# GpSimd taken out of the expert sum and of most of the front, a ring of 10 gathered rows, and the interleaving set per stage

## The edit

- `RING` is 10 rather than 8, so a slot fetches rows 2s+8 and 2s+9. The buffers y_pool and gf_row are gone, and a few front buffers are moved or share memory.
- Nothing of the expert sum is GpSimd's. `owner` reads the mix from the stage that the front has reached at the row's slot (`MIXES`; `CALM` in the stages it doesn't name; `None` for the tail).
- `reached` follows a table, `PACE`, in which every stage gets a share of the slots between the old marks (`SHARES`).
- The level masks, the rotary products and the merge sum run on VectorE; a mask is issued one level ahead of the subtraction.
- `keys_first` of a unit moves into the slot before, so that all choices are done one slot earlier.
- The final gain is loaded for each tile into the tile's h2 buffer when its last dot is done (`final_gain`), the squares of the tile's end go to y_dve, and waits follow from that.

```diff
-RING = 8
+RING = 10
+SHARES = {"qy": (76, 29), "norm": 12, "proj": 105, "att": 120, "datt": 35, "el": 35, "ch": 250, "dec": 110,
+          "out": 15, "merge": 110, "op": 45}
+def pace():
+    out = [(0.0, READY), (0.6, READY + 10)]
+    slot = 0.6
+    for q in range(1, NBK):
+        names = [n for n, _ in LENGTHS if q == NBK - 1 or n not in ("datt", "dec")]
+        total = sum(sum(SHARES[n]) if n == "qy" else SHARES[n] for n in names)
+        end = 104.0 + 122.0 * (q - 1)
+        per = (end - slot) / total
+        slot += per * SHARES["qy"][0]
+        for n in names:
+            out.append((slot, START[q][n]))
+            slot += per * (SHARES["qy"][1] if n == "qy" else SHARES[n])
+        out.append((end, START[q]["qy"] + HEAD_QY))
+        slot = end
+    out.append((slot + 20, END + 1))
+    return out
...
 def reached(slot):
-    marks = [(0.0, READY), (0.6, READY + 10)]
-    for q in range(1, NBK):
-        marks.append((104.0 + 122.0 * (q - 1), START[q]["qy"] + 23))
-    marks.append((marks[-1][0] + 20, END + 1))
-    for (s0, p0), (s1, p1) in zip(marks, marks[1:]):
+    for (s0, p0), (s1, p1) in zip(PACE, PACE[1:]):
...
+MIXES = {"proj": "pe dve pe dve pe dve pe dve", "merge": "pe dve dve pe dve dve pe dve",
+         "op": "pe dve pe dve pe dve pe dve", "qy": "pe dve pe dve pe dve pe dve",
+         "ch": "pe dve pe pe dve pe pe dve", "dec": "pe pe dve pe pe dve pe pe", None: "pe pe dve pe pe pe dve pe"}
+CALM = "pe pe pe pe pe pe dve pe"
 def owner(kk):
...
-    if u < 46:
-        return ("pe", "dve", "pe", "pool", "pe", "dve", "pe", "pe")[k % 8]
-    return ("pe", "pe", "dve", "pe", "pe", "pool", "pe", "pe")[k % 8]
+    return MIXES.get(stage_at(kk // 2 + 1), CALM).split()[k % 8]
...
@@ front_dve, proj @@
             for r in range(5):
                 yield S["proj"] + 3 * (r + NSHIFT + 1) + 2
+                t, u = self.ropet[:, r % 2, :], self.ropeu[:, r % 2, :]
+                e.wait_ge(self.p_copied, NPROJ * q + NSHIFT + r + 1)
...
+                e.tensor_tensor(t[:, 0:N], self.qraw[:, r % 2, 0:N], self.cs[:, 0, 0:N], ALU.mult
+                                ).then_inc(self.rot_t, 1)
...
+                    z = e.tensor_tensor(self.qT[:, r, 0:N], t[:, 0:N], u[:, 0:N], ALU.add)
...
@@ front_dve, ch @@
+            def level_mask(C, n):
+                e.tensor_tensor(self.alv[:, (NL * C + n) % 2, :, :], self.araw[:], two(self.lmask[:, n + 1, :], NP4),
+                                ALU.mult).then_inc(self.c_level, 1)
...
                 for n in range(NL):
+                    if n + 1 < NL:
+                        yield A + 9 + 4 * n
+                        level_mask(C, n + 1)
                     yield A + 11 + 4 * n
...
@@ front_dve, merge @@
+                yield S["merge"] + 6 * m + 5.8
+                e.wait_ge(self.m_mul, 2 * at + 2)
+                e.tensor_tensor(self.merged(N)[:, m, :], self.half[:, m % 2, 0, 0:N], self.half[:, m % 2, 1, 0:N],
+                                ALU.add).then_inc(self.m_by, 1)
...
@@ experts_sp, token_rows @@
             if m >= 2:
-                e.wait_ge(self.ss_by, m - 1)
+                e.wait_ge(self.y_by2, m - 1)
...
+        def final_gain(m):
+            e.wait_ge(self.dots_by, PH * SLOTS * (m + 1) if m < TILES else NSLOT)
+            e.dma_start(self.hrow[:, m % 2, :], i["final_g"].to_broadcast([P, D])).then_inc(self.gf_in, 16)
...
             if u % PH == 0 and m:
+                yield s + 0.9
+                final_gain(m - 1)
                 yield s + 2.0
...
@@ experts_pool @@
         for s in range(1, NSLOT + 1):
             yield float(s)
-            for kk in (2 * s - 2, 2 * s - 1):
-                if owner(kk) == "pool":
-                    self.accumulate(e, kk, "pool", self.yp, self.pool_acc)
-                    yield s + 0.3
-            for kk in (2 * s + 6, 2 * s + 7):
+            for kk in (2 * s + RING - 2, 2 * s + RING - 1):
                 if kk < NU * TOPK:
                     yield s + 0.5
                     fetch(kk)
...
@@ accumulate, first row of a tile @@
-            e.wait_ge(self.tile_done, tile_of(u))
+            if tile_of(u):
+                e.wait_ge(self.ss_by, tile_of(u))
...
@@ experts_dve @@
-            if u + 1 < NU and j < len(steps):
-                steps[j](u + 1)
+            if s == 0:
+                keys_first(1)
+            if u + 1 < NU and j + 1 < len(steps):
+                steps[j + 1](u + 1)
+            if u + 2 < NU and j == SLOTS - 1:
+                keys_first(u + 2)
...
@@ finish_dve @@
+        e.wait_ge(self.gf_in, 16 * (m + 1))
...
-                e.activation(self.hrow[0:n, m % 2, :], self.x2[0:n, :], ACT.Square, accum_out=self.col[0:n, 0:1]
+                e.activation(self.ya[0:n, :], self.x2[0:n, :], ACT.Square, accum_out=self.col[0:n, 0:1]
...
@@ experts_pe, a tile's end @@
-                for y in (self.ya, self.yp):
-                    for d in range(2):
-                        z = e.matmul(self.acc[0:n, d, :], places, y[:, d * 512:(d + 1) * 512], start=False,
-                                     stop=y is self.yp)
+                for d in range(2):
+                    z = e.matmul(self.acc[0:n, d, :], places, self.ya[:, d * 512:(d + 1) * 512], start=False,
+                                 stop=True)
```

More of the change, by code:

```diff
@@ L1 @@
+import functools
 from contextlib import ExitStack, contextmanager
@@ L98, in reached, with stage_at @@
     return END + 1
+def stage_at(slot):
+    at = reached(slot)
+    if at >= END:
+        return None
+    return max((start, name) for table in START for name, start in table.items() if start <= at)[1]
 def interleave(experts, front):
@@ L113, in owner @@
         return "pe"
-    if u < 46:
-        return ("pe", "dve", "pe", "pool", "pe", "dve", "pe", "pe")[k % 8]
-    return ("pe", "pe", "dve", "pe", "pe", "pool", "pe", "pe")[k % 8]
-OWN = {name: [n for n in range(NU * TOPK) if owner(n) == name] for name in ("pe", "dve", "pool")}
+    return MIXES.get(stage_at(kk // 2 + 1), CALM).split()[k % 8]
+OWN = {name: [n for n in range(NU * TOPK) if owner(n) == name] for name in ("pe", "dve")}
 def owned(name, kk):
@@ L424, in buffers @@
             self.st0 = s1("state", P, NP4, NB, P)
-            self.dbd = [s1(f"bd{n}", P, NP4, 2, TS) for n in range(5)]
+            self.dbd = [s1(f"bd{n}", P, NP4, 2, TS) for n in range(4)]
+            self.dbd.append(self.dbd[0])
             self.dtm = [s1(f"tm{n}", Q, NP4, P) for n in range(5)]
@@ L1413, in front_dve @@
                 yield S["proj"] + 3 * (r + NSHIFT + 1) + 2
+                t, u = self.ropet[:, r % 2, :], self.ropeu[:, r % 2, :]
+                e.wait_ge(self.p_copied, NPROJ * q + NSHIFT + r + 1)
                 e.wait_ge(self.rope_in, 16 * (q + 1))
-                e.wait_ge(self.rot_done, 5 * q + r + 1)
                 if r >= 2:
                     e.wait_ge(self.rot_by, 5 * q + r - 1)
-                e.tensor_tensor(self.ropeu[:, r % 2, 0:N], fb[:, 4 + r % 2, 0:N], self.cs[:, 1, 0:N], ALU.mult
+                e.tensor_tensor(t[:, 0:N], self.qraw[:, r % 2, 0:N], self.cs[:, 0, 0:N], ALU.mult
+                                ).then_inc(self.rot_t, 1)
+                e.wait_ge(self.rot_done, 5 * q + r + 1)
+                e.tensor_tensor(u[:, 0:N], fb[:, 4 + r % 2, 0:N], self.cs[:, 1, 0:N], ALU.mult
                                 ).then_inc(self.rot_u, 1)
-            e.wait_ge(self.rot_u, 5 * (q + 1))
+                e.wait_ge(self.rot_t, 5 * q + r + 1)
+                e.wait_ge(self.rot_u, 5 * q + r + 1)
+                if r < 4:
+                    z = e.tensor_tensor(self.qT[:, r, 0:N], t[:, 0:N], u[:, 0:N], ALU.add)
+                else:
+                    for tl in range(2):
+                        part = slice(tl * P, (tl + 1) * P)
+                        z = e.tensor_tensor(self.kT[:, (2 * q + tl) % 3, :], t[:, part], u[:, part], ALU.add)
+                    if last(q):
+                        z = e.tensor_tensor(self.kdec[:], t[:, BT:NX], u[:, BT:NX], ALU.add)
+                z.then_inc(self.rot_by, 1)
+            e.wait_ge(self.rot_by, 5 * (q + 1))
             yield from self.fenced(e, q, "np", S["proj"] + 64)
@@ L1845, in front_pool @@
                 yield from self.fenced(e, q, "de", S["dec"] + 58)
-            merged = self.merged(N)
-            for m in range(KT):
-                yield S["merge"] + 6 * m + 5.8
-                e.wait_ge(self.m_mul, 2 * (KT * q + m) + 2)
-                e.tensor_tensor(merged[:, m, :], self.half[:, m % 2, 0, 0:N], self.half[:, m % 2, 1, 0:N], ALU.add
-                                ).then_inc(self.m_by, 1)
-            e.wait_ge(self.m_by, KT * (q + 1))
             yield from self.fenced(e, q, "om", S["merge"] + 53)
@@ L1920, in experts_sp @@
             if u % PH == 0 and m:
+                yield s + 0.9
+                final_gain(m - 1)
                 yield s + 2.0
-                rows = P
                 e.wait_ge(self.y_by2, m)
@@ L1934, in experts_sp @@
```

(2 more changed lines are left out.)

104 lines of the change are left out of this document (31 added, 73 removed).

## The computation

```
h  = rms_norm(x); P = h @ w_in + b_in                 # 768 attention, 1696 RWKV, 2048 gate columns
A  = window attention (8 heads of 64, 2 key heads, window 128, sinks, rotary on 16 dims)
B  = RWKV-7 time mixing (8 heads of 64, delta-rule state, token by token)
x  = x + (sigmoid(gate_a)*(A @ w_up_a) + sigmoid(gate_b)*(B @ w_up_b)) @ w_o
h2 = rms_norm(x)                                      # then the experts:
for each of 8 heads: scores s = (h2 @ w_query) against 2x128 sub-keys; top 16 of each half;
                     top 16 of the 256 sums -> 16 expert ids of 16384, gate = softmax of their scores
act = gelu(u[id] . h2);  x = x + sum over 8x16 experts of gate*act*v[id];  y = rms_norm(x)*g
```

## Baseline

| | |
|---|---|
| time, median of 3 runs | 4547.98 us (4529.64 to 4549.56) |
| the profiled execution, its own time | 4551.5 us, span 4549.5 us |
| busy share of the span | PE 75%, DVE 63%, POOL 52%, ACT 31% |
| granted TensorE clock, mean | 0.872 |
| gathers (GpSimd's DMA queue) | 1107 MB, 62.9% of the DMA engines' time |
| other DMAs | 227 MB, 13.9% |
| mean rate | 294 GB/s |

### Profiler output for the unedited kernel

One profiled execution on the slowest core, in us unless ns is written; L12 is line 12 of the kernel. 1 busy time (PEld: TensorE's weight loads), 2 busy tenths in 40 slices (PEclk: granted clock), 3 DMA queues, 4 the chain that ended last, 5 costly groups with the idle time before them and its releaser, 6 DMA issues.

```text
span 4549.5 us, 41408 instructions
## 1 busy us (share of the span) xinstructions
PE 3413.3 (75%) x12507; PEld 2126.7 (47%) x12507; DVE 2886.5 (63%) x5600; ACT 1424.7 (31%) x3836; POOL 2357.7 (52%) x1725
## 2 busy tenths in 40 slices
PE   7689777478889785687987865677898866666666
PEld 6487554256656442454744532455574522222221
DVE  1441456777656568787565566676545777777776
ACT  2321224423333244233432244222242322222222
POOL 0320235766446356774454534675434666676665
PEclk9799888789999887898998987897799988788888
DMA  4005887766889887777898875667688999999998
GB/s 142 18 28 174 313 292 301 261 247 255 307 335 423 326 328 267 272 273 298 328 395 349 316 287 201 230 254 265 219 299 335 397 386 400 380 385 389 378 383 319
DMA packets 248497, 1337.13 MB, mean 294 GB/s; under 512 B 32409, under 2 KB 67097, under 8 KB 112322
## 3 DMA queue, kind: packets, MB, share of 16 engines
q0 software_dynamic: 152064, 1107.36, 62.9%
q1 hardware_dynamic: 96210, 227.13, 13.9%
HBM read 1302.71 MB, written 32.70 MB: 294 GB/s over the span
## 4 chain that ended last, share of the span: by engine, by line
PE 22%; DMA 10%; POOL 7%; DVE 6%; issue 6%; ACT 3%; SPq 1%; POOLq 0%; DVEq 0%; ACTq 0%
PE acc L2180 9%; DMA ring<-in_uv_dram,expert_id 8%; PE front L936 4%; PE front L991 2%; DVE ring L2082 2%; POOL ring L1952 2%; POOL ring L1982 2%; POOL y_pool L1985 2%; PE front L677 1%; PE front L954 1%; DVE y_dve L1980 1%; DMA score_rows<-score_out 1%; ACT diag L2148 0%; ACT L2132 0%; DMA weights_in<-in_w_all_dram 0%
## 5 line engine op out<-in xcount | busy, mean ns | idle before, releaser
L1952 POOL DMA_INDIRECT ring<-in_uv_dram,expert_id x1056 | 1249.4, 1183 | 1700.8 <-PE acc L2180 970.2
L2180 PE MATMUL acc<-ring,diag 128*128 128x512 f32 (+1 forms) x2860 | 1557.2, 686 | 593.7 <-ACT diag L2148 571.0
L2082 DVE CUSTOM_DVE_ANT_0 ring<-ring,h_tile 128x1024 f32<-128x1024 f32 x1056 | 1444.7, 1388 | 455.5 <-DMA ring<-in_uv_dram,expert_id 351.6
L2180 PEld LDWEIGHTS acc<-ring,diag 128*128 128x128 f32 (+1 forms) x2860 | 574.4, 213 | 1381.8 <-ACT diag L2148 737.7
L2132 ACT ACTIVATE acts<-dots 128x2 f32<-128x2 f32 x528 | 107.4, 203 | 984.1 <-DVE dots L2082 891.5
L1982 POOL TENSOR_SCALAR ring<-ring,weights 128x1024 f32<-128x1024 f32 x117 | 353.0, 3017 | 51.6 <-ACT weights L2136 48.0
L1980 DVE SCALAR_TENSOR_TENSOR y_dve<-ring,weights,y_dve 128x1024 f32<-128x1024 f32 x206 | 290.0, 1408 | 82.5 <-ACT weights L2136 76.0
L677 PE MATMUL front<-hT,weights_in 128*128 128x257 f32 (+7 forms) x1280 | 301.1, 392 | 11.2 <-DVE hT L1394 11.2
L1985 POOL TENSOR_TENSOR y_pool<-y_pool,ring 128x1024 f32<-128x1024 f32 x117 | 297.5, 2543 | 9.8
L677 PEld LDWEIGHTS front<-hT,weights_in 128*128 128x128 f32 (+2 forms) x1280 | 240.7, 189 | 79.9 <-issue 17.7
L2148 ACT ACTIVATE diag<-ident,weights 128x128 f32<-128x128 f32 x690 | 251.9, 390 | 49.2 <-POOLq L457 25.4
(11 more groups left out here) (356 smaller groups left out, 4620.2 us busy)
## 6 DMA issues: line engine op xcount, KB each, us to landing
weights_in<-in_w_all_dram SPq DMA_DIRECT2D x272, 512.0 KB, 6.6
ring<-in_uv_dram,expert_id POOLq DMA_INDIRECT x1056, 8.9
s_unit<-score_rows SPq DMA_DIRECT2D x66, 128.0 KB, 8.4
score_rows<-score_out SPq DMA_DIRECT2D x64, 128.0 KB, 8.5
x_rows<-in_x_dram SPq DMA_DIRECT2D x8, 512.0 KB, 10.7
sub_keys<-in_sub_keys_dram SPq DMA_DIRECT2D x4, 1024.0 KB, 15.3
x_rows<-x_rows SPq DMA_DIRECT2D x8, 512.0 KB, 9.0
h_rows<-h_rows SPq DMA_DIRECT2D x8, 512.0 KB, 8.1
```

The source lines that it names most:

```text
L1952: e.indirect_dma_start(out=self.ring[:, kk % RING, :], out_offset=None, in_=self.i["uv"], in_offset=bass.IndirectOffsetOnAxis(ap=self.idx[ ...
L2082: n = e.tensor_tensor_reduce(part, part, self.hrow[:, m % 2, :], 1.0, 0.0, ALU.mult, ALU.add, self.dot[:, z, k:k + 1])
L2180: z = e.matmul(self.acc[0:n, d, :], self.diag[:, (at - 1) % 4, 0:n], self.ring[:, kk % RING, D + d * 512:D + (d + 1) * 512], start=first, ...
```

## On the chip

Run time went down by 6.4%.

The changed kernel takes 4247.11 us (median of 4 runs, 4244.39 to 4257.17) beside 4541.16 us for the kernel before (4 runs, 4529.64 to 4549.56): a ratio of 0.9358, 95% interval 0.9328 to 0.9388, or 294 us less. The profiled execution took 4257.2 us, 294.3 less than that of before.

The account below looks back on a forecast made before the run. It took DMA to bound the tail and nearly op and qy, and the other stages to be bound by neither DMA nor one engine, mostly chains between engines. Terms -66-41-65-25-20+5 = -212 gave 4336 us, range 4130 to 4520.

Parts of the forecast that it names:

- rival A: Ring and pace lift block 1's DMA share from 0.80 to 0.90, the other blocks likewise: 4190 us; chance 0.18.
- Step 1: Beside the fronts, moving slots between stages by the new pace saves 22 us a block, 66 for three.
- Step 2: In proj and merge PE loses 30 rows, -41 us; 36 gained in other stages taken as hidden.
- Step 3: In ch, masks made by VectorE end PE's 98.6 us of waits; two thirds counted, -65 us.
- Step 4: Ring of 10, earlier choices and no GpSimd pair before a gather shorten VectorE's waits for gathers: -25 us.
- Step 5: Beside the fronts VectorE gains 208 us of work, gets 110 back from shorter dots, idles enough: 0 net.
- Step 6: In the tail, gathers no longer wait behind sums: -20 us, between 0 and -35.
- Step 7: The gain row loaded again for every tile, four loads in the DMA-bound tail: +5 us, no wait.
- D: Slower: VectorE becomes the queue on which ch ends, at a share of about 0.85: 4638 us; chance 0.09.
- E: Gather issue on GpSimd stretches the dots, so removing the sums returns nothing; chance counted in D.
- B: VectorE takes back most: three fifths of its added 208 us land on the chains: 4461 us; chance 0.15.
- C: Nothing moves: removed waits were slack of chains ending at the fences, DMA does the rest: 4548 us; chance 0.07.

Follow-up runs that it names:

- pace_linear: The changed kernel with the old straight line between the marks in place of the table of slots per stage: 4281.9 us, ratio 0.9414.
- one_mix: The changed kernel with the mix of owners of ch in every stage of the front rather than one per stage: 4340.9 us, ratio 0.9539.
- sums_alone: The kernel before, ring of 8 kept, with only GpSimd's rows of the expert sum given to VectorE: 4419.2 us, ratio 0.9719.
- masks_pool: The changed kernel with the level masks of ch made by GpSimd again: 4291.5 us, ratio 0.9433.
- idle_wait8: The changed kernel with a ring of 8 and two scratch GpSimd additions every 4th tail slot, waiting for that slot's weight: 4337.7 us, ratio 0.9546.
- idle_adds8: The changed kernel with a ring of 8 and two scratch GpSimd additions every 4th tail slot, without waiting for a weight: 4336.7 us, ratio 0.9541.
- idle_one: The changed kernel, ring of 10, with two scratch GpSimd additions on a single partition every 4th tail slot: 4249.4 us, ratio 0.9335.
- ring8: The changed kernel with the old ring of 8 rows rather than 10: 4278.5 us, ratio 0.9408.

## Afterwards

### Why the prediction came out as it did

The time came 89 us below the 4336 forecast: inside the stated range, 13 us below the forecast's own range of 4260 to 4420, and nearer to rival A's 4190 than to the forecast. 7 of the 89 are the kernel before, which took 4541 us over all runs rather than 4548. The path was right: each part that was measured gave time. The sizes were not. Three terms were too small and two too large, and that these errors partly cancel is luck.

Undoing ring, pace, masks and mix costs 23 + 25 + 34 + 82 = 164 us, the sums alone are worth 128, together 292 of the 294. The close fit is chance: each part is sure to some 20 us, the first four were taken out of the changed kernel and the fifth put into the kernel before, and they overlap (masks and sums both shorten the wait for masks). But no large part is missing.

- **Step 1, pace: -66 put down, 25 measured.** The slots moved as counted, and el came to 64.6 us where 65 was said. But the prices were averages. op, qy, norm and out gave back 3.7 us a slot and not 5.5, and ch charged 7.1 for a further slot and not 4.4 (pace_linear).
- **Step 2, PE's rows: -41 put down, 82 measured (by one_mix, whose mix is not quite the old one).** The price of a row in proj and merge held (1.37 put down, 1.7 measured). What was missed is the other side. The 36 rows that PE gains in att, el and the decode stages were taken as merely hidden; they take rows off VectorE there, and giving 34 of them back costs 28 us in att, datt and el.
- **Step 3, masks: -65 put down, 34 measured.** No wait for masks is left. But of the 98.6 us part had gone with GpSimd's sums (70.0 are left in sums_alone, 63.4 in masks_pool), and 14 came back as PE's wait for VectorE's subtraction. "Two thirds" was a third.
- **Step 4, ring: -25 put down, 23 measured**, for the ring alone. VectorE's wait for gathers is 191.8 us, under the 300 named; with the old ring it is 301.7.
- **Step 5, VectorE's load: 0 put down.** The mean dot, 1.244 us against 1.25, and the busy time, 0.8% below before against "within 3%", came as said; of the 152 us that the dots gave back, 95 lie ahead of slot 368, where 110 was put down. But "net 0" counted only VectorE's own time; taking the sums away gave some 60 us ahead of the tail in sums_alone, with 86 sums more on VectorE there.
- **Step 6, the tail: -20 put down, 60 to 71 measured (after and sums_alone), outside its bounds of 0 to -35.** This is the step that failed in its reasoning. The ceiling was read off the end of the last front, 397 GB/s at a share of 0.98, but that stretch had GpSimd sums in it too. Without them, 413 to 419 GB/s. A busy share of 0.96 looked full; the ring of eight rows stalled behind the sum on every fourth slot, and the share hid it: additions alone, put back beside a ring of 8, bring the 384 GB/s and the 0.97 back (idle_wait8, idle_adds8). Step 4 had named the pair in front of a gather on GpSimd's queue and priced it with the ring at 25 us.
- **Step 7, the gain row: +5 put down.** It lands in 6.3 us and no VectorE wait for it is listed. Its cost wasn't measured by itself.

Of the rivals, A's condition was met half way: the DMA share over block 1's five windows is 698 us of 829, 0.84, from 0.80 toward 0.90. D, and E with it, falls with the mean dot and with VectorE's share in ch, 205.06 of 258.2 us, 0.79, against the 0.78 that was named for the stretch gone and the 0.85 at which D decides. B and C fall with the result. Of the signs of being wrong none came clearly: the three segments to slot 348 are 68, 65 and 90 us shorter, the last of them 20 past the 70 named.

### What to carry to other kernels

Keep the queue that issues gathers free of long work, or hold enough rows in flight to cover it: either was enough in this tail (5.19 us a slot with 8 rows and a free queue, 5.17 with 10 rows and the additions, 5.57 with neither), and the two together gave no more. A DMA share of 0.96 is no proof of a bound; read the ceiling from a stretch that has nothing of the suspected kind in it. Price work moved off an engine per stage, at both ends: where it leaves, and what it relieves where it no longer goes.

### What the hardware showed that was not expected

A GpSimd addition holds up the dots and sums of VectorE that begin beside it, and nearly as much on one partition as on 128. In idle_adds8 a dot beside the additions takes 3.91 us, 2.7 more than the 1.22 of an undisturbed one; one addition takes 2.82. On one partition instead of 128 the tail's dots still average 1.440 us (1.481 on 128, 1.224 without). It matters which begins first: in idle_one's tail 21 dots were under way when an addition began, and they average 1.22 us; the 35 that began during one average 3.24. The Trainium skill, SBUF — State Buffer, "SBUF: two separate sides", says that the two engines share a port pair by an exclusive lock, held for the whole instruction by whichever starts first, against VectorE operations with two SBUF inputs; these numbers agree in the main. The dot of 3.91 us doesn't fit to the letter: it began 0.47 us ahead of the addition and was held all the same.

The DMAs of the tail, 97 to 98% of their bytes gathers, reach 413 to 419 GB/s on this one core. The figure of about 358 GB/s quoted ahead of the result is no limit here; the Trainium skill, HBM Reference, "Specifications (TRN2)", gives some 425 for a core that streams alone, and the runs agree with that.

A gather lands later in the faster kernel, 10.9 us after its issue in the median where it was 8.9; with the old ring (ring8) it is 9.9. In the tail it is 16.2 us with 10 rows and 10.9 with 8, at the same 413 GB/s: there the two further rows only wait longer.
